# Post-norm and next pre-norm taken together, one 128-token block at a time, in a three-sub-layer encoder kernel

## What was changed

Two new helpers do the post-norm with the residual update (`post_tb`) and the pre-norm with the transposes (`norm_tb`) for one block. `out_proj_fused` computes both halves of the output projection of a block and then calls the two helpers, before the next block; it stands after the mixers and after the cross-attention. After the feed-forward the projection stays as it was, and `post_tb`, the store, the load of the next tile's block and `norm_tb` follow block by block. The pre-norm at the head of each sub-layer goes, except for the first tile. `norm_tb` transposes a block into one bank and copies it to `hT` with one VectorE operation; the gain vector of the post-norm is loaded ahead of the projection.

```diff
+        def norm_tb(tb, gi, xn, junkN):
+            c1 = slice(tb, tb + 1)
+            fw.op("act", lambda e: e.activation(out=xn[:, tb, :], in_=xres[:, tb, :], func=AF.Square, accum_out=ssN[:, c1]),
+                  reads=[B(XN[tb])], writes=[B("xn%d" % tb), B("ssN%d" % tb)])
+            fw.op("act", ... func=AF.Ln, scale=1.0 / D, bias=EPS ...)
+            fw.op("act", ... func=AF.Exp, scale=-0.5 ...)
+            fw.op("dve", lambda e: e.tensor_scalar(out=xn[:, tb, :], in0=xres[:, tb, :], scalar1=rstdN[:, c1], scalar2=None, op0=ALU.mult),
+                  reads=[B(XN[tb]), B("rstdN%d" % tb)], writes=[B("xn%d" % tb)])
+            bi = 2 * tb
+            pv = ps[bi][:].bitcast(BF16)
+            for kc in range(8):
+                fw.op("pe", lambda e: e.transpose(out=pv[:, kc * 128:(kc + 1) * 128], in_=xn[:, tb, kc * 128:(kc + 1) * 128], identity=ident_bf[:]),
+                      reads=[B("xn%d" % tb), B("ident_bf")], writes=[PSB[bi]], signal=(kc == 7))
+            fw.op("dve", lambda e: e.tensor_tensor(out=hT[:, :, tb * 128:(tb + 1) * 128], in0=pv[:, 0:1024].rearrange("p (k t) -> p k t", k=8),
+                                                   in1=gcols[:, gi, :].unsqueeze(2).to_broadcast([128, 8, 128]), op=ALU.mult),
+                  reads=[PSB[bi], B("gcols")], writes=[B("hT")])
+
+        def post_tb(tb, tmps, junkP):
+            c1 = slice(tb, tb + 1)
+            for half in range(2):
+                fw.op("act", ... Square of ps[2 * tb + half], accum_out=ss[:, bi:bi + 1] ...)
+            tt("dve", ssum[:, c1], ss[:, 2 * tb:2 * tb + 1], ss[:, 2 * tb + 1:2 * tb + 2], ALU.add, ...)
+            fw.op("act", ... func=AF.Ln ...)
+            fw.op("act", ... func=AF.Exp, scale=-0.5 ...)
+            for half in range(2):
+                tt("dve", tmp[:], ps[bi][:], gbuf[:, half * 512:(half + 1) * 512], ALU.mult, ...)
+                fw.op("dve", lambda e: e.scalar_tensor_tensor(out=xs, in0=tmp[:], scalar=rstd[:, c1], in1=xs, op0=ALU.mult, op1=ALU.add), ...)
+
+        def out_proj_fused(actT, actbuf, gain_d, gi_next, scope):
+            xn, junkN, junkP, tmps = boundary_bufs(scope)
+            fw.dma("sp", ... gbuf <- gain_d ...)
+            g0 = next_group()
+            g1 = next_group()
+            for tb in range(4):
+                for half, (si, views) in enumerate((g0, g1)):
+                    wv = views[0]
+                    for kc in range(8):
+                        fw.op("pe", lambda e: e.matmul(ps[2 * tb + half][:], lhsT=actT[:, kc, tb * 128:(tb + 1) * 128], rhs=wv[:, kc, :], start=(kc == 0), stop=(kc == 7)),
+                              reads=[B(actbuf), RB[si]], writes=[PSB[2 * tb + half]], signal=(kc == 7))
+                post_tb(tb, tmps, junkP)
+                norm_tb(tb, gi_next, xn, junkN)
+            group_done()
...
-                with arena.scope() as ph:
-                    rms_to_hT(ph, xres, XN, 4, 0, hT, "hT")
-                    fw.barrier()
                 if ti == 0:
+                    with arena.scope() as ph:
+                        xn0, junkN0, _, _ = boundary_bufs(ph)
+                        for tb in range(4):
+                            norm_tb(tb, 0, xn0, junkN0)
+                        fw.barrier()
...
-                    out_proj_tokmajor(mergedT, "mergedT", [(0, 8)])
-                    post_norm_residual(ph, g_mix_post)
+                    out_proj_fused(mergedT, "mergedT", g_mix_post, 1, ph)
                     fw.barrier()
...
-                with arena.scope() as ph:
-                    rms_to_hT(ph, xres, XN, 4, 1, hT, "hT")
-                    fw.barrier()
...
-                out_proj_tokmajor(oxT, "oxT", [(0, 8)])
-                post_norm_residual(ph2, g_xa_post)
+                out_proj_fused(oxT, "oxT", g_xa_post, 2, ph2)
                 fw.barrier()
...
-                with arena.scope() as ph:
-                    rms_to_hT(ph, xres, XN, 4, 2, hT, "hT")
-                    fw.barrier()
...
                 out_proj_tokmajor(actT, "actT", [(0, 8), (8, 16), (16, 22)])
-                post_norm_residual(ph3, g_ffn_post)
+                for tb in range(4):
+                    post_tb(tb, tmps3, junkP3)
+                    ev = fw.dma("sp", ... out_d <- xres[:, tb, :] ...)
+                    out_events.append(ev)
+                    if ti + 1 < ntiles:
+                        fw.dma("sp", ... xres[:, tb, :] <- x_d of the next tile ...)
+                        norm_tb(tb, 0, xn3, junkN3)
                 fw.barrier()
-            for tb in range(4):
-                ... the same store and load, after the barrier
```

More of the change, by code:

```diff
@@ L317, in build @@
         ssum = sb(st, "ssum", [128, 4], F32)
+        ssN = sb(st, "ssN", [128, 4], F32)
+        lnN = sb(st, "lnN", [128, 4], F32)
+        rstdN = sb(st, "rstdN", [128, 4], F32)
         lnv = sb(st, "lnv", [128, 4], F32)
@@ L577, in post_norm_residual @@
                           reads=[B(tn), B("rstd"), B(XN[tb])], writes=[B(XN[tb])])
+        def norm_tb(tb, gi, xn, junkN):
+            c1 = slice(tb, tb + 1)
+            fw.op("act", lambda e: e.activation(out=xn[:, tb, :], in_=xres[:, tb, :], func=AF.Square, accum_out=ssN[:, c1]),
+                  reads=[B(XN[tb])], writes=[B("xn%d" % tb), B("ssN%d" % tb)])
+            fw.op("act", lambda e: e.activation(out=lnN[:, c1], in_=ssN[:, c1], func=AF.Ln, scale=1.0 / D, bias=EPS), reads=[B("ssN%d" % tb)], writes=[B("lnN%d" % tb)])
+            fw.op("act", lambda e: e.activation(out=rstdN[:, c1], in_=lnN[:, c1], func=AF.Exp, scale=-0.5), reads=[B("lnN%d" % tb)], writes=[B("rstdN%d" % tb)])
+            fw.op("dve", lambda e: e.tensor_scalar(out=xn[:, tb, :], in0=xres[:, tb, :], scalar1=rstdN[:, c1], scalar2=None, op0=ALU.mult),
[8 more added lines that the diff above has]
+                  reads=[PSB[bi], B("gcols")], writes=[B("hT")])
@@ new lines, in post_tb @@
+        def post_tb(tb, tmps, junkP):
+            c1 = slice(tb, tb + 1)
+            for half in range(2):
+                bi = 2 * tb + half
+                jt, jn = tmps[half]
+                fw.op("act", lambda e: e.activation(out=jt[:].bitcast(BF16)[:, 0:512], in_=ps[bi][:], func=AF.Square, accum_out=ss[:, bi:bi + 1]),
+                      reads=[PSB[bi]], writes=[B(jn), B("ssP%d" % tb)])
+            tt("dve", ssum[:, c1], ss[:, 2 * tb:2 * tb + 1], ss[:, 2 * tb + 1:2 * tb + 2], ALU.add, [B("ssP%d" % tb)], [B("ssumP%d" % tb)])
+            fw.op("act", lambda e: e.activation(out=lnv[:, c1], in_=ssum[:, c1], func=AF.Ln, scale=1.0 / D, bias=EPS), reads=[B("ssumP%d" % tb)], writes=[B("lnP%d" % tb)])
+            fw.op("act", lambda e: e.activation(out=rstd[:, c1], in_=lnv[:, c1], func=AF.Exp, scale=-0.5), reads=[B("lnP%d" % tb)], writes=[B("rstdP%d" % tb)])
+            for half in range(2):
+                bi = 2 * tb + half
+                tmp, tn = tmps[half]
+                tt("dve", tmp[:], ps[bi][:], gbuf[:, half * 512:(half + 1) * 512], ALU.mult, [PSB[bi], B("gbuf")], [B(tn)])
+                xs = xres[:, tb, half * 512:(half + 1) * 512]
+                fw.op("dve", lambda e: e.scalar_tensor_tensor(out=xs, in0=tmp[:], scalar=rstd[:, c1], in1=xs, op0=ALU.mult, op1=ALU.add),
+                      reads=[B(tn), B("rstdP%d" % tb), B(XN[tb])], writes=[B(XN[tb])])
@@ new lines, in boundary_bufs @@
+        def boundary_bufs(scope):
+            xn = sb(scope, "xn", [128, 4, D], BF16)
+            junkN = None
+            junkP = None
+            tmps = [(sb(scope, "pn_a", [128, 512], F32), "pn_a"), (sb(scope, "pn_b", [128, 512], F32), "pn_b")]
+            return xn, junkN, junkP, tmps
+        def out_proj_fused(actT, actbuf, gain_d, gi_next, scope):
+            xn, junkN, junkP, tmps = boundary_bufs(scope)
+            fw.dma("sp", lambda e: e.dma_start(out=gbuf[:], in_=gain_d[0:1, :].to_broadcast([128, D])), writes=[B("gbuf")], dsem=ds_g)
+            g0 = next_group()
[9 more added lines that the diff above has]
+            group_done()
@@ L929, in build @@
                     mergedT = sb(ph, "mergedT", [128, 8, TT], BF16)
-                    sga = sb(ph, "sga", [128, TT], F32); sgs = sb(ph, "sgs", [128, TT], F32)
-                    m1 = sb(ph, "m1", [128, TT], F32); m2 = sb(ph, "m2", [128, TT], F32)
+                    phm = arena.scope().__enter__()
+                    sga = sb(phm, "sga", [128, TT], F32); sgs = sb(phm, "sgs", [128, TT], F32)
+                    m1 = sb(phm, "m1", [128, TT], F32); m2 = sb(phm, "m2", [128, TT], F32)
                     for half in range(2):
@@ L961, in build @@
                     fw.barrier()
-                    out_proj_tokmajor(mergedT, "mergedT", [(0, 8)])
-                    post_norm_residual(ph, g_mix_post)
+                    phm.__exit__(None, None, None)
+                    out_proj_fused(mergedT, "mergedT", g_mix_post, 1, ph)
                     fw.barrier()
@@ L1070, in build @@
                 fw.barrier()
+                xn3, junkN3, junkP3, tmps3 = boundary_bufs(ph3)
```

(15 more changed lines are left out.)

## The program it belongs to

```python
def rms_norm(x, gain):
    y = x * lax.rsqrt(jnp.mean(x * x, axis=-1, keepdims=True) + RMS_EPS)
    return y * gain
...
    h = rms_norm(x, norm_mix_pre)            # x: (8, 4096, 1024) float32
    proj = h @ w_in                          # 1024 x 4096
    q, k, v, u, gate_logits = split(proj)
    o_attn = stick_breaking_attention(q, k, v)
    o_ssm = s5_branch(u, ...)
    merged = gate_attn * (o_attn @ w_branch_attn) + gate_ssm * (o_ssm @ w_branch_ssm)
    x = x + rms_norm(merged @ w_out, norm_mix_post)
    h = rms_norm(x, norm_xa_pre)
    x = x + rms_norm(memory_cross_attention(h, mem_n, xa_wq, xa_wk, xa_wv, xa_wo), norm_xa_post)
    h = rms_norm(x, norm_ffn_pre)
    x = x + rms_norm(conv_ffn(h, w_up, conv_w, conv_b, w_down), norm_ffn_post)
```

## The kernel as it stood

| | before |
|---|---|
| time, median of 2 runs | 6295.41 us (6239.33 to 6351.49) |
| profiled execution: its time, its span | 6237.98 us, 6236.4 us |
| TensorE matmuls busy | 3751.5 us (60%) |
| VectorE busy | 2776.6 us (45%) |
| ScalarE busy | 2882.0 us (46%) |
| mean granted TensorE clock, slowest core | 0.807 |
| chain that ended last: PE, DVE, ACT, issue, DMA | 35%, 19%, 19%, 13%, 8% |
| ScalarE square of a block of `xres`, 128x1024 | 96 of them, mean 1056 ns |
| VectorE update of half a block of `xres`, 128x512 | 192 of them, 750 to 753 ns |

### Profiler output for the unedited kernel

How to read it: one execution, slowest core, us unless ns; L and a number is a source line. 1 busy time by engine, 2 the same in 40 slices (tenths; PEclk the granted TensorE clock), 3 DMA queues, 4 the chain that set the end, 5 groups by cost and what they waited for, 6 DMA issues and landing times.

```text
span 6236.4 us, 76256 instructions; the slowest of 8 cores (6185.1 to 6236.4 us)
## 1 busy us (share of the span) xinstructions
PE 3751.5 (60%) x21424; PEld 1623.0 (26%) x21424; DVE 2776.6 (45%) x5011; ACT 2882.0 (46%) x4197; POOL 331.5 (5%) x812
## 2 busy tenths in 40 slices
PE   0014556564756566674666666776666657677748
PEld 0002223222322233222232222322332223322223
DVE  2205335543555363723554244642637326274235
ACT  0002235232535252553447443792529925289535
POOL 0000001000100010000100001000100001000002
PEclk9656768777877787797878878997879987689867
DMA  6970214102310232011400123002320022300113
GB/s 79 107 108 18 71 58 132 35 28 68 113 54 8 71 92 92 7 42 53 135 25 8 58 61 118 18 8 71 92 92 1 8 71 85 98 1 8 41 48 109
DMA packets 444242, 372.58 MB, mean 60 GB/s; under 512 B 50816, under 2 KB 431744, under 8 KB 443264
## 3 DMA queue, kind: packets, MB, share of 16 engines
q1 hardware_dynamic: 426448, 328.91, 17.6%
q0 software_dynamic: 17392, 38.80, 5.4%
HBM read 389.70 MB, written 55.57 MB: 71 GB/s over the span
## 4 chain that ended last, share of the span: by engine, by line
PE 35%; DVE 19%; ACT 19%; issue 13%; DMA 8%; SPq 4%; POOL 1%; DVEq 1%; ACTq 1%; POOLq 0%
PE pp L233 35%; ACT arena L233 17%; DVE arena L233 17%; SPq L233 4%; DMA out<-xres 2%; POOL arena L233 1%; DVE xres L233 1%; DMA ring<-w_in_bf 1%; ACT hT L233 1%; DMA gcols<-norm_mix_pre 1%; DVE hT L233 1%; DMA ring<-w_out_bf 1%; DVEq L230 1%; DMA xres<-x 1%; DMA gbuf<-norm_xa_post 1%
## 5 line engine op out<-in xcount | busy, mean ns | idle before, releaser
L233 ACT ACTIVATE arena<-pp 128x1024 bf16<-128x1024 f32 (+5 forms) x1866 | 1469.3, 806 | 1438.1 <-PE pp L233 1335.5
L233 PE MATMUL pp<-hT,ring 128*128 128x512 bf16 (+1 forms) x8960 | 1303.3, 356 | 183.6 <-DMA ring<-w_in_bf 91.1
L233 DVE TENSOR_TENSOR arena<-arena 128x1024 bf16<-128x1024 bf16 (+8 forms) x1400 | 792.2, 578 | 659.1 <-PE pp L233 473.6
L233 ACT ACTIVATE arena<-arena 128x1024 bf16<-128x1024 bf16 (+6 forms) x838 | 714.5, 853 | 290.8 <-DVE arena L233 176.4
L233 PEld LDWEIGHTS pp<-hT,ring 128*128 128x128 bf16 (+1 forms) x8960 | 615.5, 108 | 856.6 <-issue 427.3
L233 PE MATMUL pp<-ident_bf,arena 128*128 128x128 bf16 x1040 | 122.4, 305 | 1065.5 <-DVE arena L233 1065.5
L233 PE MATMUL pp<-arena,kT 64*128 64x512 bf16 (+3 forms) x2304 | 454.4, 397 | 421.9 <-ACT arena L233 412.2
L233 PE MATMUL pp<-ring,arena 128*128 128x512 bf16 x2464 | 593.2, 407 | 186.2 <-DVE arena L233 138.6
L233 DVE SCALAR_TENSOR_TENSOR arena<-arena,convw 128x512 f32<-128x512 f32 x704 | 528.2, 751 | 115.1 <-ACT arena L233 61.1
L233 PE MATMUL pp<-arena,ntri 128*128 128x512 bf16 (+3 forms) x1152 | 454.5, 400 | 0.0
L233 PE MATMUL pp<-arena,nones 128*128 128x512 bf16 (+2 forms) x1088 | 439.7, 405 | 0.6 <-DVE arena L233 0.4
(11 more groups left out here) (131 smaller groups left out, 2923.4 us busy)
## 6 DMA issues: line engine op xcount, KB each, us to landing
ring<-up_bf SPq DMA_DIRECT2D x176, 512.0 KB, 4.0
ring<-w_in_bf SPq DMA_DIRECT2D x64, 1024.0 KB, 5.7
ring<-down_bf SPq DMA_DIRECT2D x32, 1024.0 KB, 5.4
xres<-x SPq DMA_DIRECT2D x32, 512.0 KB, 4.4
ring<-w_out_bf SPq DMA_DIRECT2D x16, 1024.0 KB, 7.1
ring<-wq_bf SPq DMA_DIRECT2D x16, 1024.0 KB, 7.3
ring<-wo_bf SPq DMA_DIRECT2D x16, 1024.0 KB, 5.3
out<-xres SPq DMA_DIRECT2D x32, 512.0 KB, 5.2
```

The lines of the kernel that those rows point to most:

```text
L233: inst = getattr(eng, name)(*a, **k)
```

## On the chip

Slower: a run takes 4.7% more time than it did.

The changed kernel takes 6520.11 us in the median (6482.37 to 6576.93, 11 runs), beside 6248.62 us of the kernel before (10 runs). The ratio is 1.0467, 95% interval 1.0413 to 1.0521: 4.7% slower, near 290 us. In the profiled executions the slowest core spans 6487.4 us where it spanned 6236.4.

The account below looks back on a forecast made before the run. No engine full, a serial chain where the change acts: +144 us at 16 boundaries, +105 after the feed-forward, some 12 less at the end, sum +237 on 6239 us; predicted 6490 us, 6370 to 6620, slower 0.78.

Parts of the forecast that it names:

- TensorE waits out the chain of every block: At the 16 fused boundaries: transposes of block tb precede matmuls of block tb+1, so each block's chain costs about 7.8 us.
- all that is not matmuls of the projection: At a fused boundary: four chains, a table load and a 1.4 us copy make 34 us where 29.2 stood.
- Each burst starts at the lower clock, 1 to 2 us more: In the fused projection: 64 matmuls run in four bursts after pauses, each probably beginning at the lower clock, 1 to 2 us more.
- The term for the 16 boundaries: After mixers and cross-attention: +4 to +14 us a boundary, likely +9, at 16 boundaries +144 us.
- After the feed-forward store, reload and both norms of a block run in series: At seven boundaries: four blocks in series make 50 to 66 us against 41.6, likely +15 each, +105 us.
- The guess for the transfers: After the feed-forward: store and reload of the residual take 6 to 10 us a block.
- The last end gets 12 us shorter: At the kernel's end, after the last tile's feed-forward: some 12 us shorter.

## Review

### Why the prediction was right, and where its sizes missed

The forecast was 6490 us, 4% slower, from a sum of +237 us on 6239 (which makes 6476; the 14 us between the two are not explained); measured were 4.7%, near +290 us. A boundary is here the stretch from the output projection of one sub-layer to the first matmul of the next; 16 of them, after the mixers and after the cross-attention, have the fused projection, and seven lie between a feed-forward and the next tile. The main cause of the measured outcome is the order in which in-order engines meet waiting work. The change put each block's transposes ahead of the next block's matmuls in TensorE's list, and the square of a reloaded block ahead of the next block's squares in ScalarE's. The first cost 158 to 159 us and the second 115 to 119 us of the spans of cores 4 and 5. Both parts were tested alone. With the 16 fused boundaries back in the old form, all four blocks at a time, those after the mixers took 404 us together and those after the cross-attention 363 (478 and 444 changed, 400 and 364 before), while the other part kept its loss. With only the loop after the feed-forward split, so that all pre-norms come last, that boundary fell from 58 to 60 us to 30 to 33.

**TensorE waits out the chain of every block: right.** The forecast said about 7.8 us a block with the transposes. The trace shows pauses of 7.2 us and transposes of 0.8 to 1.0 us. The forecast put all that is not matmuls of the projection at 34 us a boundary; on core 4 it was 34 after the cross-attention (31 before) and 35 after the mixers (30 before). With all matmuls ahead of the norms, and not one instruction more or less, the boundary fell from 55.7 to 42 to 44 us, under the 44 to 47 us before; with the transposes one block behind the matmuls it fell to 38 to 39 us after the cross-attention and 41 to 42 us after the mixers. So working by block was no loss; where the transposes stood was. The Trainium skill states in "TensorE: Matmul & The Clock Gate", section "Step-by-step: what each phase is for", that matmuls stay in program order and only weight loads are pulled ahead. By that rule, the trace agrees: matmuls of block 1, whose weights and inputs had been there since block 0's, began only after the transposes that waited 7.23 us.

**Each burst starts at the lower clock, 1 to 2 us more: right.** On core 3, 16 matmuls behind a pause took 5.3 to 6.1 us after the cross-attention and 4.7 to 6.1 after the mixers, against 3.6 at the higher of TensorE's two levels (1.2 and 2.4 GHz). Beside the undivided projection of the kernel before, the four bursts together took 21.6 us where 14.2 stood after the cross-attention, and 20.5 where 15.8 stood after the mixers (means, core 4): 1.8 and 1.2 us a burst. With 20 more matmuls, whose results nobody uses, in each pause, the boundary after the cross-attention fell from 55.7 to 48 to 52 us, and the granted clock over it rose from 0.74 to 0.90. The Trainium skill, "TensorE: Matmul & The Clock Gate", section "HAM oscillation — how this bites in real kernels", describes bursts with waits between them that each start at the lower clock; the 5.3 to 6.1 us agree for the bursts behind a pause. The term for the 16 boundaries, +9 us each or +144, came out at near +10 each, +158.

**After the feed-forward store, reload and both norms of a block run in series: right, with one wait left out.** Forecast were 50 to 66 us, likely 57; measured 58 to 60 against 42, so 115 to 119 us for seven in place of 105. The guess for the transfers, 6 to 10 us a block, was met at its low end: the reload was issued 2.7 us after the store and took some 3.6 us to land, 6.3 in all. With the forecast's 4.7 us for the post-norm and 1.9 for the norm that would make 12.9 us a block, but the trace shows 14.7. The 1.8 us more are covered by a wait on VectorE, where the sum of a block's squares stands behind the copy of the block ahead to `hT` and so behind its transposes: it starts 2.1 us after the squares are done. This is read from the trace; no run took that wait away alone.

**The last end gets 12 us shorter: wrong.** It became 0.4 to 1.2 us shorter: 16.6 us, where 17.0 to 17.9 stood. The forecast gives no working for its 12 us, which would have left some 5 or 6. In the changed code the squares write their unread output into the two buffers that the residual updates read, so the squares of a block wait for the updates of the block before, 4.1 us a block. With a buffer of their own the last end took 13.5 us and not 16.6. That is 3 us of the 11 missing. The rest is VectorE's own work: even then a block takes 3.0 to 3.1 us with VectorE busy throughout, and the first can begin only 3.7 us before the last matmul ends, when its second bank is complete. Four blocks less this start are some 8.5 us, an estimate from these two numbers, ahead of any table load or store, so the forecast's 5 or 6 us were out of reach.

**Left out of the sum: the stage behind.** The up-projection, which no edit touches, took 9 to 12 us longer over the eight tiles on cores 4 and 5; why is open (last section). With 14 us at the fused boundaries, 10 to 14 after the feed-forward and 11 at the end, this makes up most of the some 50 us between the sum and the measurement.

### What to carry to other kernels

When stages are merged block by block, write down the resulting list of each engine, and ask of every entry what stands behind it that could already run: an instruction that waits for another engine blocks all of them. Software-pipeline the merged loop, so that what waits on the chain of block n is issued after the independent work of block n+1; the same instructions gave 55.7, 42 to 44 or 38 to 42 us a boundary by order alone. Of the two repairs, transposes one block behind and pre-norms last after the feed-forward, each was run alone and left the kernel no faster than before, as the other part still lost. Both together were not run; if they add, these boundaries take 891 us on core 4 (362 + 308 + 221) where the kernel before takes 1060, an estimate from the stages of the two runs. Look also at outputs that nobody reads: a shared scrap buffer is a dependency like any other.

### What was not expected of the hardware

Extra matmuls made the kernel faster: 1280 of them, none of whose results is used, took the ratio to the kernel before from 1.047 to 1.028 (1.016 to 1.040), as more of the matmuls behind them ran at the higher of TensorE's two levels; the granted clock over such a boundary was 0.89 to 0.95 and not 0.65 to 0.77.

An untouched stage also changed: the up-projection took 794.1 us for eight tiles, not 781.7; 785.7 with the pauses filled, and 782.9 with the tile-wide norms back. Early in the last one, ScalarE on core 4, changed kernel and then the kernel before:

```profile
6302.72 0.60 ACT L233 ACTIVATE arena<-pp 128x512 f32<-128x512 f32 x1 [0.99 <-POOL arena L233]
```

```profile
6060.28 0.60 ACT L233 ACTIVATE arena<-pp 128x512 f32<-128x512 f32 x1 [0.19 <-POOL arena L233]
```

ScalarE enters 0.4 us later (3.7 us after the stage's first matmul, 3.3 before), and then some of its waits for GpSimd's halo copies are 0.8 to 1.0 us where they had been 0.2, until both kernels go on at one pace. The stage takes 1 to 2 us a tile more on average. That the clock at the start decides it would fit these sums, but no run changed it alone; the cause stays open.
